# Order of norm tiles, weight splits and sparse-head factors in a two-block transformer kernel

**Trace summary.** The page is one execution under the profiler, slowest core; times in us unless marked ns, Lnnn a source line. Parts: engine busy times, 40 slices in busy tenths (PEclk is TensorE's granted clock), DMA queues, the critical chain, the costliest instruction groups (busy, mean ns, idle before and its releaser), DMA issues.

```text
span 2681.6 us, 32390 instructions
## 1 busy us (share of the span) xinstructions
PE 2623.4 (98%) x13274; PEld 2147.2 (80%) x13274; DVE 1403.5 (52%) x2074; ACT 1009.6 (38%) x1561; POOL 185.3 (7%) x167
## 2 busy tenths in 40 slices
PE   7999999999999999999999999999999999999998
PEld 5888888888786668888888888888887888888887
DVE  7688577774435645555445544254324555544432
ACT  3677332222346754222333232232224553322221
POOL 0000100000104531000110000000000000000000
PEclk8999999999999999999999999999999999999999
DMA  7433145565220002332332223323222222233231
GB/s 293 142 126 111 63 160 185 183 217 155 99 66 32 25 17 79 105 100 93 100 98 87 95 94 103 94 86 102 95 95 87 71 74 98 80 101 102 92 97 57
DMA packets 78756, 278.89 MB, mean 104 GB/s; under 512 B 8704, under 2 KB 11008, under 8 KB 78224
## 3 DMA queue, kind: packets, MB, share of 16 engines
q1 hardware_dynamic: 78608, 276.82, 31.1%
HBM read 274.69 MB, written 2.10 MB: 103 GB/s over the span
## 4 chain that ended last, share of the span: by engine, by line
PE 93%; DVE 4%; ACT 2%; issue 1%; DMA 1%; SPq 1%; POOL 0%; DVEq 0%; ACTq 0%
PE bank L543 27%; PE bank L545 27%; PE bank L544 27%; PE bank L639 1%; PE bank L640 1%; PE bank L641 1%; PE bank L891 1%; PE bank L918 1%; DVE w_lo L1678 1%; PE bank L936 1%; ACT w_hi L1122 1%; PE bank L490 1%; DMA raw<-in_hg_v 1%; SPq L2435 0%; DVE nsa_probs L2087 0%
## 5 line engine op out<-in xcount | busy, mean ns | idle before, releaser
L543 PE MATMUL bank<-h_hi,w_hi 128*128 128x512 f32 (+1 forms) x2344 | 889.5, 379 | 18.4 <-ACT nsa_probs_t L1436 7.6
L545 PE MATMUL bank<-h_hi,w_lo 128*128 128x512 f32 (+1 forms) x2344 | 879.8, 375 | 0.0
L544 PE MATMUL bank<-h_lo,w_hi 128*128 128x512 f32 (+1 forms) x2344 | 879.6, 375 | 0.0
L1678 DVE TENSOR_TENSOR w_lo<-raw,w_hi 128x1024 fp32r<-128x1024 f32 (+2 forms) x430 | 521.6, 1227 | 479.4 <-ACT w_hi L1122 478.8
L1122 ACT ACTIVATE w_hi<-raw 128x1024 fp32r<-128x1024 f32 (+2 forms) x430 | 435.0, 1032 | 393.5 <-PE bank L545 336.2
L543 PEld LDWEIGHTS bank<-h_hi,w_hi 128*128 128x128 f32 x2344 | 442.1, 189 | 104.3 <-ACT nsa_probs_t L1436 10.9
L545 PEld LDWEIGHTS bank<-h_hi,w_lo 128*128 128x128 f32 x2344 | 442.3, 189 | 80.1
L544 PEld LDWEIGHTS bank<-h_lo,w_hi 128*128 128x128 f32 x2344 | 442.6, 189 | 78.7 <-issue 0.7
L543 PE MATMUL bank<-mid_hi,w_hi 128*128 128x512 f32 (+1 forms) x770 | 290.4, 377 | 0.0
L544 PE MATMUL bank<-mid_lo,w_hi 128*128 128x512 f32 (+1 forms) x770 | 289.4, 376 | 0.0
L545 PE MATMUL bank<-mid_hi,w_lo 128*128 128x512 f32 (+1 forms) x770 | 289.4, 376 | 0.0
(11 more groups left out here) (340 smaller groups left out, 2715.3 us busy)
## 6 DMA issues: line engine op xcount, KB each, us to landing
raw<-in_up SPq DMA_DIRECT2D x88, 512.0 KB, 3.6
raw<-in_bup SPq DMA_DIRECT2D x88, 512.0 KB, 3.5
raw<-in_ada SPq DMA_DIRECT2D x80, 512.0 KB, 4.5
raw<-in_down SPq DMA_DIRECT2D x32, 512.0 KB, 3.8
raw<-in_bdown SPq DMA_DIRECT2D x32, 512.0 KB, 3.6
raw<-in_b_conv SPq DMA_DIRECT2D x24, 512.0 KB, 3.4
staged<-in_ada SPq DMA_DIRECT2D x16, 512.0 KB, 14.2
raw<-in_down SPq DMA_DIRECT2D x16, 384.0 KB, 3.2
```

The lines of the kernel that those rows point to most:

```text
L543: e.matmul(out[:, tokens], hi[:, ws], x_hi, start=first and i == 0, stop=False)
L544: e.matmul(out[:, tokens], hi[:, ws], x_lo, start=False, stop=False)
L545: m = e.matmul(out[:, tokens], lo[:, ws], x_hi, start=False, stop=last and i == nk - 1)
L1678: e.tensor_tensor(w_lo[q % SPLIT_SLOTS][:, 0:n], source[:, 0:n], hi.bitcast(F32), ALU.subtract).then_inc(weights_lo.up(q), 1)
```

**Old kernel.**

- median of 3 runs: 2682.89 us (2682.67 to 2684.24)
- the profiled execution: 2683.3 us, span 2681.6 us
- granted TensorE clock, mean: 0.992
- TensorE matmul busy: 2623.4 us (98%)
- TensorE weight load busy: 2147.2 us (80%)
- VectorE busy: 1403.5 us (52%)
- ScalarE busy: 1009.6 us (38%)
- GpSimd busy: 185.3 us (7%)
- chain that ended last: TensorE 93%, VectorE 4%, ScalarE 2%, others 1% or less

**Task.**

```python
def first_block(x, c, ...):
    ...
    for layer in range(2):
        mod = silu(c) @ ada_w[layer] + ada_b[layer]
        sh1, sc1, g1, sh2, sc2, g2 = jnp.split(mod, 6, axis=-1)
        hmix = rmsnorm(x, norm_mix[layer]) * (1.0 + sc1) + sh1
        y = hgrn2_mixer(hmix, ...) if layer == 0 else nsa_mixer(hmix, ...)
        x = x + g1 * y
        hffn = rmsnorm(x, norm_ffn[layer]) * (1.0 + sc2) + sh2
        x = x + g2 * conv_ffn(hffn, ...)
    return rmsnorm(x, final_norm)

def second_block(x, ...):
    x = x + 0.5 * swiglu(rmsnorm_2(x, norm_ffn1_g), ...)
    x = x + hybrid_mixer(rmsnorm_2(x, norm_mix_g), ...)
    x = x + 0.5 * swiglu(rmsnorm_2(x, norm_ffn2_g), ...)
    return rmsnorm_2(x, final_norm_g)
```

**Modification.** Four things are reordered. Norms: all eight tiles of the first half are made before `finish_norm`, the third weight unit is split ahead of the second half's factor, and the third and fourth units' first halves are multiplied one after the other and not interleaved; in the token products the second half's mean comes one unit earlier. Stream: the ada units begin after ten FFN units and not after four. Sparse heads: the factors of step t are made at the end of step t on VectorE and not within step t+1, and the first head's transposes and their copies move ahead in the step. Behind the last step, half of one output product moves ahead of `values(14)`.

```diff
@@ stream_plan
-    plan += ffn0[:4] + mix(ffn0[4:-8], ada[0][40:] + ada[1]) + ffn0[-8:]
+    plan += ffn0[:10] + mix(ffn0[10:-8], ada[0][40:] + ada[1]) + ffn0[-8:]
@@ TensorE, products_by_halves
                 for half in range(2):
-                    for a in (0, 2):
-                        keys = names[a:a + 2] if half else [(*n, "half") for n in names[a:a + 2]]
+                    for a, b in ((0, 2), (2, 3), (3, 4)):
+                        keys = names[a:b] if half else [(*n, "half") for n in names[a:b]]
                         between = (4, lambda: means(norm, 1)) if half == 0 and a == 0 else None
-                        multiply(outs[a:a + 2], qs[a:a + 2], HALVES[half], rows(h_hi, h_lo), h_made(norm, half), 0, KT, True, True,
+                        multiply(outs[a:b], qs[a:b], HALVES[half], rows(h_hi, h_lo), h_made(norm, half), 0, KT, True, True,
                                  keys, between)
@@ TensorE, token_products_by_halves
-                        if half == 0 and kp == 2:
+                        if half == 0 and kp == 1:
                             means(norm, 1)
@@ TensorE, sparse heads
                 scores(t, 0)
                 scores(t, 1)
+                if t >= 2:
+                    transposes(t - 1, 0)
                 if t < 2:
                     later_keys(5 + 2 * t)
                 else:
...
                 scores(t, 2)
-                if t >= 1:
-                    transposes(t - 1, 0)
+                if t == 1:
+                    transposes(0, 0)
...
+            no_part(1, 0, 3)
             values(14)
             compressed_values(7)
             transposes(15, 0)
-            no_part(1, 0, 6)
+            no_part(1, 3, 3)
             transposes(15, 1)
@@ ScalarE, finish_norm
                 first = walk.taken - n
+                split_to(first + 3)
                 inverse_rms(norm, 1)
-                split_to(first + 3)
-                norm_tiles(norm, range(6, KT), 0)
                 split_to(first + 4)
                 norm_tiles(norm, range(KT), 1)
@@ ScalarE, add_to_x
-                    norm_tiles(s.norm, range(ahead_of(s) + 1, 6), 0)
+                    norm_tiles(s.norm, range(ahead_of(s) + 1, KT), 0)
@@ ScalarE, sparse heads
                     exponentials_of(t, 0)
+                if 2 <= t < 17:
+                    transposed_copy(t - 1, 0)
+                if t < 16:
                     exponentials_of(t, 1)
...
-                if 1 <= t < 17:
-                    transposed_copy(t - 1, 0)
+                if t == 1:
+                    transposed_copy(0, 0)
@@ VectorE, finish_norm
                 first = walk.taken - n
-                split_to(first + 3)
-                norm_tiles(norm, range(6, KT), 0, g)
                 split_to(first + 4)
                 norm_tiles(norm, range(KT), 1, g)
@@ VectorE, add_to_x
-                norm_tiles(s.norm, range(6), 0, g, amid=(ahead_of(s) - 1, lambda: residual(s, KT - 1, 1, HALVES[1])))
+                norm_tiles(s.norm, range(KT), 0, g, amid=(ahead_of(s) - 1, lambda: residual(s, KT - 1, 1, HALVES[1])))
@@ VectorE, sparse heads
                     maxima(t, 0)
-                if 1 <= t < 17:
-                    factors(t - 1)
-                if t < 16:
                     maxima(t, 1)
                     if br == 0:
                         compressed_max(pair)
                 if t < 16:
                     maxima(t, 2)
+                    factors(t)
```

**Forecast.** TensorE was taken to bound the kernel, busy 2623.4 of 2681.6 us. From 2682.9 us, 8 us for the norms and 5 us for the sparse heads were subtracted, giving about 2670 us, range 2662 to 2680.

**Effect.** New time over old: 0.9894, so faster.

The changed kernel takes 2653.99 us (median of 4 runs, 2653.71 to 2654.83), the kernel before 2682.81 us: 28.8 us less, a ratio of 0.9894 with an interval of 0.9883 to 0.9906. The forecast was 2670 us with a range down to 2662.

The account below looks back on a forecast made before the run.

Parts of the forecast that it names:

- That the change can only take away waits, while the matrix work stays as it is: Whole kernel: TensorE busy 2623.4 of 2681.6 us, so only its waits in the touched stages can go; matrix work unchanged.
- Norms, 8 us of 10.3: Norm transitions and token products: TensorE's waits of 3.8, 3.2 and 3.3 us; 8 of 10.3 us counted on as gain.
- the waits for the low halves of a norm, 3.8 us in four places: Norm transitions: TensorE waits because tiles 6 and 7 of the first half are made only behind the second half's factor.
- let 2.3 us come back as waits for weights: Norm transitions: the rest of the 10.3 us, beyond the 8 counted on, returns as shorter waits for weights.
- Heads, 5 us of 9.1: Sparse heads: TensorE waits 7.6 us for copies of transposed probabilities, 1.5 us for gated ones; 5 of 9.1 us gained.
- That copying ahead of the second exponentials shares in it: Sparse heads: copying the first head's transposes before the second exponentials was part of the change credited with 5 us.
- Stream, nothing: First ada units behind six more FFN units: relieves VectorE just after the first transition, but is given no gain.
- The strongest way to the other side: Sparse heads: TensorE waits about 1 us more in each of 16 steps, netting 2691 or 2695 us; slower overall 0.06.

**Why the prediction was right in direction and short in size.**

The forecast was 2670 us with a range of 2662 to 2680, 13 us less than before: 8 us of TensorE's waits behind the norms, 5 us of its waits in the sparse heads. Measured were 2654.0 us, 28.8 us less.

The measured cause, outright: the change took 19.5 us of waits away from TensorE, which is busy nearly all the time, and TensorE's own busy time fell by 9.0 us for the same matmuls, most of it because it was granted half clock in fewer stretches. By parts, each timed alone on the kernel before: the norms' reordering 14.7 us, the sparse heads' 11.6 us (10.0 of them from the place of the gate factors on VectorE), the stream's order 2.6 us, not told apart from zero. They add to 28.9 us. That this meets the 28.8 of the whole is in part luck: the traces of single parts also gained clock in stages that they do not touch (the heads' stage 1.4 us with the norms' part alone, the token products 1.1 us with the heads' part alone).

Of the 15.8 us that the forecast lacked, the traces show 9.0 as busy time and 6.5 as waits. The waits that it named gave 16.6 us and not 13, and 2.9 us of waits for weights, which it did not count, went too.

- *That the change can only take away waits, while the matrix work stays as it is.* This step failed most. The matmuls are the same, and they took 9.0 us less. The forecast had the granted clock of 0.992 before it and put no term on it. In the token products of before, a wait of 3.3 us was followed by a clock that averaged 0.89 over a stretch of 29.8 us, and the stage took 6.0 us more than without the wait. With the wait alone put back into the changed kernel the stage took 4.9 us more, 3.3 of wait and 1.6 of clock. With the stream's change alone the wait was there and the clock stayed full, so the term is a chance and not a fixed price. The Trainium skill, "TensorE: Matmul & The Clock Gate", section "Part 1: The HAM clock gate", says that the array falls to 1.2 GHz after it has idled for a time, and that at a kernel's start the change of clock does not come at the same matmul in every run; the clocks of 0.89, 0.94 and 1.00 behind the same wait show the like in the middle of these kernels. At least 1.0 us of the 9.0 is not the clock: the heads' stage at full clock was busy for 201.8 us with its waits and for 200.8 us without.
- *Norms, 8 us of 10.3.* With this part alone TensorE's idle time fell by 7.1 us, so the size of the waits was near; its busy time fell by 9.0 us in that trace (2.7 in the token products, 2.1 in the first FFN, 2.1 in the third FFN with the hybrid mixer, 1.4 in the heads, which this part leaves as they were), and the time by 14.7 us. The mechanism held where the chain showed it: tile 6 stood behind the third weight unit, and that behind the second half's factor (3.2 us ahead of the conv mixer), and the third unit itself stood behind that factor in the token products (3.3 us). But the waits for the low halves of a norm, 3.8 us in four places, were read wrongly: 2.8 us of them, two waits of 1.4, are still there, and only 1.0 us went. These two stand ahead of a norm's first product (1.40 us before the matmul at 316.20 us, 1.39 us before the like matmul of the kernel after), for its first tile and not for its last two. And the forecast let 2.3 us come back as waits for weights; those waits fell, from 3.3 to 0.4 us.
- *Heads, 5 us of 9.1.* The mechanism was right and the size too small. The forecast had waits of 7.6 us for the copies of transposed probabilities and of 1.5 us for gated probabilities, counted on a little over half, and named no row for the rest. Both went to zero, idle time fell by 9.6 us with this part alone, and the time by 11.6. The chain before shows why so little remained: the gating waited behind maxima which needed TensorE's next scores, and TensorE then waited for the gating's successors, a loop between the two engines. Gating at the step's end cuts the loop while the query product, some 3 us in the chain's rows, and the transposes run; with the gating alone moved the kernel gained 10.0 us.
- *That copying ahead of the second exponentials shares in it.* Hardly: with the factors moved alone the kernel gained 10.0 us, with both moved 11.6, within the spread of the runs. The earlier transposes and copies by themselves cost 48.5 us: TensorE meets the transposes up to 4.2 us before their operand is gated, and in that trace its idle time grew by 32.7 us and its busy time, at a lower clock, by 18.6.
- *Stream, nothing.* Near enough in time, which was not separated from no change, but not in waits: the trace with it alone shows 2.2 us of waits for weights gone in the first FFN and 1.2 us of a wait for a later ada sum come in their place.
- *The strongest way to the other side: VectorE standing for the last exponentials, so that the banks of the next scores come free later.* It does stand, 14.7 us in 16 steps, as foreseen. TensorE hardly sees it: its waits for VectorE's maxima ahead of the scores went from 1.8 to 1.1 us. The change moved a wait from the bound engine to one that is busy half the time.

Left open: which part of the change each piece of the lost half clock belongs to. The traces of norms alone (2614.4 us busy), stream alone (2620.0) and heads alone (2621.7) differ from before in clock in stages too that they leave untouched, and a trace is one execution.

**What to carry to other kernels.**

Where one engine is busy nearly all of the time, look in the chain for a loop: work of a helper engine that is ready, standing in program order behind work that needs the bound engine's next result; move it ahead of that, and check that its new wait falls on an engine with slack. Move the producer before the consumer: the same reordering with only the consumer moved cost 48.5 us. And price a wait of TensorE above its length, as a chance: the one of 3.3 us cost 4.9 to 6.0 us of its stage here in five traces, and in a sixth little more than itself.

**What the runs showed of the hardware.**

The fall of TensorE's clock behind a wait did not repeat: in the token products, with the same wait of 3.3 us ahead of the same matmuls, the stage took 29.0, 28.0, 28.0, 27.9, 27.9 and 27.2 us in six traces (the last with 0.6 us of a further wait, at full clock), and 23.0 without it. It fell behind short waits as well: in the heads before, the clock was 0.57 from 824 to 828 us, after a stretch of 9 us in which TensorE was busy 7.16 us and no single wait was above 1.8 us (columns as below):

```profile
815.00:824.00 9.00, 7.16 (x57) 1.00 0.19 60
824.00:828.00 4.00, 4.00 (x22) 0.57 0.00 0
```

With the same waits the heads' stage ran at 1.00 in two other traces, with the norms' part alone and with the stream's part alone. In the first FFN, the kernel before and the one with the norms' part alone were busy for the same 4.29 us of 6.50, and went on at 0.53 of the clock in the one and at 1.00 in the other (us, TensorE busy, granted clock, DMA share, GB/s; before, then norms alone):

```profile
350.00:356.50 6.50, 4.29 (x18) 1.00 0.46 130
356.50:360.00 3.50, 3.50 (x11) 0.53 0.96 344
```

```profile
350.00:356.50 6.50, 4.29 (x18) 1.00 0.52 159
356.50:360.00 3.50, 3.50 (x18) 1.00 0.84 304
```

So a price that goes by the length of the wait alone does not fit these traces.
